# Expert rows gathered in two phases per tile, the v rows by token, summed in four column strips

### What is the reference?

```python
def peer(xn, wq, subkeys, u, v):
    ...
    q = (xt @ wq).reshape(t, PEER_HEADS, 2, PEER_DKEY // 2)
    sc = jnp.einsum('thcd,hcnd->thcn', q, subkeys).astype(jnp.float32)
    sv, si = lax.top_k(sc, PEER_TOPK)
    cand = (sv[:, :, 0, :, None] + sv[:, :, 1, None, :]).reshape(t, PEER_HEADS, PEER_TOPK * PEER_TOPK)
    best, bi = lax.top_k(cand, PEER_TOPK)
    i1 = jnp.take_along_axis(si[:, :, 0], bi // PEER_TOPK, axis=-1)
    i2 = jnp.take_along_axis(si[:, :, 1], bi % PEER_TOPK, axis=-1)
    eidx = (i1 * PEER_NKEYS + i2).reshape(t, PEER_HEADS * PEER_TOPK)
    gate = jax.nn.softmax(best, axis=-1).reshape(t, PEER_HEADS * PEER_TOPK).astype(xn.dtype)
    n_c = t // PEER_CHUNK

    def chunk(args):
        xc, ec, gc = args
        h = jnp.einsum('td,tkd->tk', xc, u[ec])
        a = gc * jax.nn.gelu(h)
        return jnp.einsum('tk,tkd->td', a, v[ec])
```

### What does the change do?

The expert table is read as 32,768 rows of 4 KB, u at even places and v at odd ones; the indices are doubled for it. For each tile a first phase gathers 128 times one u row per token, into six slots, and VectorE makes the dots. Gelu and gate then run once for the 128 x 128 block, and the block and the indices (plus one) are transposed. In a second phase each gather fetches the 128 v rows of one token, into eight slots of their own. The token's 128 coefficients stand in one column of 63 otherwise zero ones, and a window of 32 of these columns is the weight matrix: the product lands in the token's row of one 32-partition strip of `acc`. Four tokens, one per strip, make a group, and each half of 512 columns is a matmul. VectorE no longer adds v rows. The front of the next tile is planned from two groups before the second phase on. The loops are written out.

```diff
@@ -47,13 +47,14 @@
 EPS = 1e-6
 NEG = -1e30
 GELU_C = float(np.sqrt(2.0 / np.pi))
-RING = 8
+UR, VR = 6, 8
 GRP = 4
-GPE = 3
-ITERS = KTOT // RING
+NG = KTOT // GRP
+QUARTER = KTOT // 4
+ZSLOTS = 2 * QUARTER
 SLOTS = 4
 WQ_SLOTS = 7
-KEYS = 5
+KEYS = 4
 
 
...
@@ -81,6 +82,12 @@
 def half_at(t, i):
 
     return i if t % 2 == 0 else 1 - i
+
+
+def token_at(m):
+
+
+    return QUARTER * (m % 4) + m // 4
 
 
...
@@ -118,8 +125,7 @@
 
 def later_topk(n):
 
-    half = 3 * PH // 2
-    return GAPS - half + n if n < half else GAPS + (n - half) * 3 // 2
+    return 19 + n * 14 // 24
 
 
...
@@ -168,7 +174,7 @@
     put(15, "pe", "x2_turn")
     put(16, "act", "x2_turned")
     put(16, "dve", "x2_scale")
-    step = 1 if topk is first_topk else 2
+    step = 1
     for h in range(PH):
         put(17 + step * h, "act", "pq_out", h)
...
+    last = topk(3 * PH - 1) + 1
+    put(last, "dve", "idx_odd")
+    put(last, "pe", "idx_turn")
+    put(last, "act", "idx_turned")
     return plan
 
...
@@ -212,16 +222,28 @@
     done = [("place", 0), ("gates", 0)]
     ahead = [{e: [(0, s) for s in gap[e]] for e in engines} for gap in first[:START]]
     ahead.append({"pe": [], "act": [], "dve": [(0, s) for s in done]})
-    inside = [[{e: [] for e in engines} for _ in range(GAPS)] for _ in range(TILES)]
+    inside = [[{e: [] for e in engines} for _ in range(2 * NG)] for _ in range(TILES)]
     for t in range(TILES):
-        for gap in range(GAPS):
+        inside[t][NG + NG // 4 - 1]["act"].append((t, ("spread", 2)))
+        inside[t][NG + NG // 2 - 1]["act"].append((t, ("spread", 3)))
+        if t:
+            inside[t][1]["dve"].append((t - 1, ("finish",)))
+            inside[t][2]["dve"].append((t - 1, ("final_norm",)))
+    for g, gap in enumerate(first[START:]):
+        for e in engines:
+            inside[0][g][e] += [(0, s) for s in gap[e] if s not in done]
+    for t in range(1, TILES):
+        for g, gap in enumerate(plan):
+            at = NG - LEAD + g
             for e in engines:
-                own = first[START + gap] if t == 0 else plan[GAPS + gap]
-                inside[t][gap][e] += [(t, s) for s in own[e] if t or s not in done]
-                if t < TILES - 1:
-                    inside[t][gap][e] += [(t + 1, s) for s in plan[gap][e]]
-    for t in range(1, TILES):
-        inside[t][1]["dve"].append((t - 1, ("final_norm",)))
+                inside[t - 1 + at // (2 * NG)][at % (2 * NG)][e] += [(t, s) for s in gap[e]]
+    for t in range(TILES):
+        own = {"dve": [("gelu_poly",), ("gelu_gate",)], "pe": [("a_turn",)],
+               "act": [("gelu_tanh",), ("a_turned",), ("spread", 0), ("spread", 1)]}
+        for e in engines:
+            steps = inside[t][NG - 1][e]
+            at = sum(s[0] in ("turned", "values") for _, s in steps)
+            steps[at:at] = [(t, s) for s in own[e]]
     return ahead, inside
 
...
@@ -285,7 +311,9 @@
         x_banks = [z[:, i, :] for z in (turn, att_ps, acc, wide) for i in range(2)]
 
 
-        ring = sb("ring", [P, RING, 2 * D])
+        flat = sb("ring", [P, (UR + VR) * D + (ZSLOTS + 1) * 32])
+        ring = flat[:, 0:(UR + VR) * D].rearrange("p (s d) -> p s d", d=D)
+        zbuf = flat[:, (UR + VR) * D:(UR + VR) * D + (ZSLOTS + 1) * 32]
         w_out = sb("w_out_sb", [P, DC, D])
         xh = sb("xh", [P, 2, D])
...
@@ -352,16 +380,13 @@
         idx = sb("idx", [P, 2, KTOT], U32)
         gate = sb("gate", [P, 2 * KTOT])
 
-        ph = sb("ph", [P, 2, GRP])
-        pt1 = sb("pt1", [P, GRP])
-        pt2 = sb("pt2", [P, GRP])
-        pt3 = sb("pt3", [P, GRP])
-        pth = sb("pth", [P, 2, GRP])
-        pa = sb("pa", [P, 2, GRP])
-        diag = sb("diag", [P, GPE, P])
-
-
-        flat = ring[:, :, :].rearrange("p a b -> p (a b)")
+        ph = sb("ph", [P, KTOT])
+        pt = sb("pt", [P, KTOT])
+        idxf = pt
+        aT = sb("aT", [P, P])
+        idxT = sb("idxT", [P, 2, P], U32)
+
+
         xs = flat[:, 0:4096].rearrange("p (t d) -> p t d", t=TILES)
 
...
@@ -558,21 +586,31 @@
                     pool.wait_ge(sq_added, c)
                     nc.gpsimd.tensor_tensor(sqsum, sqsum, sqc[:, c % 2, :], ALU.add).then_inc(sq_added, 1)
 
+            wait_full(pool, wide_full, WIDE["vcc"])
+            nc.gpsimd.memset(zbuf, 0.0).then_inc(z_zero, 1)
+
+            table = A["uv"].rearrange("e (two d) -> (e two) d", two=2)
             for t in range(TILES):
                 for k in range(KTOT):
                     n = t * KTOT + k
                     if k % TOPK == 0:
                         pool.wait_ge(idx_ready, t * PH + k // TOPK + 1)
-                    if n >= RING:
-                        group, j = n // GRP - 2, n % GRP
-                        if j < GPE:
-                            pool.wait_ge(combined, GPE * group + j + 1)
-                        else:
-                            pool.wait_ge(vcombined, group + 1)
+                    if n >= UR:
+                        pool.wait_ge(h_ready, n - UR + 1)
                     nc.gpsimd.indirect_dma_start(
-                        out=ring[:, n % RING, :], out_offset=None, in_=A["uv"],
+                        out=ring[:, n % UR, :], out_offset=None, in_=table,
                         in_offset=bass.IndirectOffsetOnAxis(ap=idx[:, t % 2, k:k + 1], axis=0),
-                    ).then_inc(landed[n % RING], 16)
+                    ).then_inc(u_landed[n % UR], 16)
+                wait_read(pool, turn_free, TURN[("idx", t)])
+                for m in range(P):
+                    n = t * P + m
+                    q = token_at(m)
+                    if n >= VR:
+                        pool.wait_ge(v_used, n - VR + 1)
+                    nc.gpsimd.indirect_dma_start(
+                        out=ring[:, UR + n % VR, :], out_offset=None, in_=table,
+                        in_offset=bass.IndirectOffsetOnAxis(ap=idxT[:, t % 2, q:q + 1], axis=0),
+                    ).then_inc(v_landed[n % VR], 16)
 
         CONSTS = 14
...
@@ -726,37 +764,34 @@
 
                     evac(("ps", t, i), keys_s[:, i % KEYS, :, :].rearrange("p c n -> p (c n)"),
                          scale=rstd_2[:, t % 2:t % 2 + 1], cols=2 * P)
+                elif name == "idx_turned":
+                    use = TURN[("idx", t)]
+                    wait_full(act, turn_full, use)
+                    nc.scalar.activation(idxT[:, t % 2, :], turn[:, use % 2, 0:P],
+                                         ACT.Copy).then_inc(turn_free[use % 2], 1)
+                elif name == "gelu_tanh":
+                    act.wait_ge(poly_ready, t + 1)
+                    nc.scalar.activation(pt[:], pt[:], ACT.Tanh, scale=GELU_C).then_inc(tanh_ready, 1)
+                elif name == "a_turned":
+                    use = TURN[("a", t)]
+                    wait_full(act, turn_full, use)
+                    nc.scalar.activation(aT[:], turn[:, use % 2, 0:P], ACT.Copy).then_inc(turn_free[use % 2], 1)
+                    wait_read(act, turn_free, use)
+                elif name == "spread":
+                    if t == 0 and i == 0:
+                        act.wait_ge(z_zero, 1)
+                    if 4 * t + i >= 2:
+                        act.wait_ge(v_used, QUARTER * (4 * t + i - 1))
+                    slots = zbuf[:, 0:32 * ZSLOTS].rearrange("p (h c j w) -> p h c j w", h=2, c=8, j=4)
+                    nc.scalar.activation(slots[:, i % 2, :, :, 31],
+                                         aT[:, :].rearrange("p (j c) -> p c j", j=4)[:, 8 * i:8 * i + 8, :],
+                                         ACT.Copy).then_inc(spread, 1)
                 elif name == "best_exp":
                     act.wait_ge(bdiff_ready, t * PH + i + 1)
                     nc.scalar.activation(bexp[:, i % 2, :], bdiff[:], ACT.Exp,
                                          accum_out=bsum[:, i % 2:i % 2 + 1]).then_inc(bexp_ready, 1)
 
-            def group(i, q, first=False):
-
-                act.wait_ge(gelu_step, 10 * i + 5 * q + 3)
-                nc.scalar.activation(pth[:, q, :], pt3[:], ACT.Tanh, scale=GELU_C).then_inc(tanh_ready, 1)
-                act.wait_ge(gelu_step, 10 * i + 5 * q + 5)
-                for j in range(GPE):
-                    if not first:
-                        act.wait_ge(combined, 2 * GPE * i + GPE * q + j + 1 - GPE)
-                    nc.scalar.activation(diag[:, j, :], ident[:], ACT.Copy,
-                                         scale=pa[:, q, j:j + 1]).then_inc(diag_ready, 1)
-
-            def last_group():
-
-                i, q = TILES * ITERS - 1, 1
-                for part, (lo, hi) in enumerate(((0, GPE), (GPE, GRP))):
-                    act.wait_ge(gelu_step, 10 * i + 5 * q + 5 * part + 3)
-                    nc.scalar.activation(pth[:, q, lo:hi], pt3[:, lo:hi], ACT.Tanh, scale=GELU_C).then_inc(tanh_ready, 1)
-                    if part == 0:
-                        act.wait_ge(gelu_step, 10 * i + 5 * q + 5)
-                        for j in range(GPE):
```

(214 more changed lines are left out.)

### What did one profiled run look like?

How to read it: one execution, slowest core, us unless ns; L and a number is a source line. 1 busy time by engine, 2 the same in 40 slices (tenths; PEclk the granted TensorE clock), 3 DMA queues, 4 the chain that set the end, 5 groups by cost and what they waited for, 6 DMA issues and landing times.

```text
span 1737.0 us, 14724 instructions
## 1 busy us (share of the span) xinstructions
PE 1281.5 (74%) x4284; PEld 706.3 (41%) x4284; DVE 1343.8 (77%) x3433; ACT 300.9 (17%) x922; POOL 633.6 (36%) x534
## 2 busy tenths in 40 slices
PE   6999868777876767887767677887777656666666
PEld 5878634333443433443334333443444322222222
DVE  4235678999888888999788789988788787786666
ACT  4224111210111111221111112311111111111110
POOL 0000033443433434443443434444434344444442
PEclk9999979879888888998888879988888888888887
DMA  6350698989899999998999999889999899999996
GB/s 248 99 182 25 224 382 341 386 320 345 334 386 390 372 361 381 367 363 329 409 397 390 375 350 388 335 344 357 400 377 381 359 379 386 381 379 372 373 377 252
DMA packets 88554, 590.53 MB, mean 340 GB/s; under 512 B 10400, under 2 KB 11040, under 8 KB 22560
## 3 DMA queue, kind: packets, MB, share of 16 engines
q0 software_dynamic: 73728, 536.90, 78.5%
q1 hardware_dynamic: 14752, 52.76, 8.2%
HBM read 586.48 MB, written 2.10 MB: 339 GB/s over the span
## 4 chain that ended last, share of the span: by engine, by line
PE 33%; DVE 28%; DMA 27%; POOL 6%; issue 4%; ACT 2%; SPq 0%; DVEq 0%; ACTq 0%; POOLq 0%
DMA ring<-uv_dram,idx 27%; PE acc L1020 20%; DVE ring L1376 12%; POOL ring L572 6%; PE acc L806 4%; PE wide L806 3%; DVE xh L1392 2%; PE wide L979 2%; ACT diag L742 1%; ACT pth L737 1%; DVE nmax L1210 1%; PE wide L999 1%; PE wide L855 1%; DVE pt L1381 1%; DVE si L1227 1%
## 5 line engine op out<-in xcount | busy, mean ns | idle before, releaser
L1020 PE MATMUL acc<-ring,diag 128*128 128x512 f32 x1536 | 853.0, 715 | 412.6 <-ACT diag L742 412.5
L572 POOL DMA_INDIRECT ring<-uv_dram,idx x512 | 626.1, 1223 | 906.0 <-PE acc L1020 809.5
L1376 DVE CUSTOM_DVE_ANT_0 ring<-ring,xn 128x1024 f32<-128x1024 f32 x508 | 603.7, 1222 | 176.2 <-DMA ring<-uv_dram,idx 173.7
L1020 PEld LDWEIGHTS acc<-ring,diag 128*128 128x128 f32 x1536 | 342.8, 231 | 874.5 <-issue 437.3
L737 ACT ACTIVATE pth<-pt 128x4 f32<-128x4 f32 x127 | 26.1, 205 | 1049.0 <-DVE pt L1383 1049.0
L1392 DVE SCALAR_TENSOR_TENSOR xh<-ring,pa,xh 128x1024 f32<-128x1024 f32 x127 | 163.1, 1285 | 4.5
L742 ACT ACTIVATE diag<-ident,pa 128x128 f32<-128x128 f32 x381 | 125.3, 392 | 58.0 <-DVE pa L1387 58.0
L999 PEld LDWEIGHTS wide<-probs,stream 128*128 128x128 f32 x1024 | 118.8, 192 | 11.5 <-issue 11.5
L999 PE MATMUL wide<-probs,stream 128*128 128x128 f32 x1024 | 119.5, 275 | 0.0
L1093 DVE TENSOR_TENSOR w_lo<-stream,w_hi 128x1024 fp32r<-128x1024 f32 x22 | 26.8, 1222 | 44.5 <-ACT w_hi L602 44.4
L1385 DVE SCALAR_TENSOR_TENSOR pt<-pth,ph 128x4 f32<-128x4 f32 x127 | 20.6, 162 | 34.5 <-ACT pth L737 34.5
(11 more groups left out here) (206 smaller groups left out, 1129.6 us busy)
## 6 DMA issues: line engine op xcount, KB each, us to landing
stream<-wq_dram SPq DMA_DIRECT2D x43, 512.0 KB, 8.6
stream<-wpack_dram SPq DMA_DIRECT2D x30, 512.0 KB, 4.1
ring<-uv_dram,idx POOLq DMA_INDIRECT x512, 8.7
w_out_sb<-w_out_dram SPq DMA_DIRECT2D x2, 2048.0 KB, 8.1
ring<-x_dram SPq DMA_DIRECT2D x4, 512.0 KB, 6.6
xh<-x_dram SPq DMA_DIRECT2D x4, 512.0 KB, 10.6
out_dram<-xn SPq DMA_DIRECT2D x4, 512.0 KB, 6.3
subk<-subk_dram SPq DMA_DIRECT2D x1, 1024.0 KB, 9.3
```

Of the source, the lines that this page charges most:

```text
L572: nc.gpsimd.indirect_dma_start(out=ring[:, n % RING, :], out_offset=None, in_=A["uv"], in_offset=bass.IndirectOffsetOnAxis(ap=idx[:, t % 2 ...
L1020: ins = nc.tensor.matmul(acc[:, half, :], diag[:, j, :], ring[:, q * GRP + j, D + half * 512:D + (half + 1) * 512], start=start and j == 0 ...
L1376: v.tensor_tensor_reduce(ring[:, s, 0:D], ring[:, s, 0:D], xt, 1.0, 0.0, ALU.mult, ALU.add, ph[:, q, j:j + 1]).then_inc(h_ready, 1)
```

### What were the times without the change?

| | |
|---|---|
| measured time, median of 3 runs | 1741.94 us (1741.5 to 1749.14) |
| span of the profiled execution | 1737.0 us |
| TensorE busy | 1281.5 us (74%) |
| VectorE busy | 1343.8 us (77%) |
| ScalarE busy | 300.9 us (17%) |
| GpSimd busy | 633.6 us (36%) |
| DMA, mean over the span | 340 GB/s, 590.53 MB |
| share of the chain that ended last | PE 33%, DVE 28%, DMA 27%, POOL 6% |

### What did the forecast say?

It took GpSimd's issues, delayed by dots, to bound u phases and the DMA engines v phases: 4 x (211 + 185) plus 30 and 15 is about 1630 us; with 213 ahead and some 20 behind, about 1860 us, range 1730 to 2080.

### What happened to the run time?

Change in run time: +10.7%.

| | before | after |
|---|---|---|
| measured time, median | 1745.45 us (1741.5 to 1749.14) | 1934.04 us (1918.89 to 1941.14) |
| ratio | | 1.107 (95% interval 1.102 to 1.112) |
| span of the profiled execution | 1737.0 us | 1939.4 us |
| first to last gather issued | 213.3 to 1711.4 us | 214.1 to 1920.7 us |

The account below looks back on a forecast made before the run.

Parts of the forecast that it names:

- Term of the u phases: Four u phases: gathers delayed by running dots, 1.65 us each, 211 us a phase, plus 30 us for the first tile's top-k.
- Term of the v phases: Four v phases: DMA engines need about 1.33 us per 0.52 MB gather, with query weights about 185 us a phase.
- The strips overlap: TensorE's v sum: 1,024 matmuls of 32 columns in four strips, well hidden if overlapping; if not, above 2050 us.
- Twice as many issues cost time: GpSimd issues gathers one by one: 1,024 instead of 512, 1.24 us per free issue, 1,270 us for all.
- The way to the faster side: All gathers: issues fall between dots, run at 1.33 us, about 1420 us with query weights, end near 1670 us; faster 0.14.
- The 15 us put down for turning between phases: Changes between u and v phases: an allowance of 15 us in the sum of about 1630 us.

### Why was the prediction right, and which step missed?

The prediction said 1860 us, slower; 1934.04 us was measured (ratio 1.107), inside its range of 1730 to 2080 us. **The main cause of the slowdown is that the v rows had only eight slots, so that GpSimd stood still for 262.5 us until matmuls freed one.** With the same two phases and the same 14 slots, but shared by u and v gathers, that wait was 60.0 us and the kernel took 1704.84 us, 0.976 (0.973 to 0.979) of the kernel before. Sharing the slots is worth 229 us; the two phases with shared slots are faster than the kernel before.

- *Term of the u phases: 211 us each, 1.65 us per gather, plus 30 us for the first tile's top-k.* The sum was 874 us, measured 824.8 us (239.9, 199.2, 188.6, 197.1). The reason was right: an issue that meets a running dot waits until the dot ends. With only half the columns in each dot the mean issue fell from 1.13 to 0.98 us in the third tile's u phase and the kernel from 1934 to 1822 us. Only the size was a little too large, 1.47 to 1.56 us per gather in place of 1.65 in the later three phases; the first was 45 us longer than their mean, not 30. The Trainium skill, "SBUF — State Buffer", section "SBUF: two separate sides", describes such an exclusive hold between a VectorE operation with two SBUF inputs and a GpSimd operation that reads SBUF. The trace agrees as to the issues, which took up to 1.99 us instead of 0.94; it does not show the reverse, since the dots went on 1.15 us apart while an issue ran.
- *Term of the v phases: 185 us each.* **This is the step that failed**: measured 223.7, 219.7, 220.3 and 218.2 us, 881.9 us against 740 us. The prediction priced a gather by what it costs the DMA engines, 1.33 us from their busy share, and never laid out the loop from a slot's gather to its release. That loop is 3.7 us for four issues, 6.4 us until the last of the four has landed, 3.6 us for the group's matmuls and 0.2 us to the next issue: 13.96 us for eight gathers. With the slots shared, the v phases took 175.5, 175.4, 178.2 and 159.4 us; the last is 1.245 us per gather, so 1.33 us was not even a floor. With half of the matmuls left out and eight slots, the loop was 11.72 us and the last v phase 196.3 us, so TensorE's time is part of it. How the rest divides between the time to landing and the release of four slots at once was not tested.
- *The strips overlap.* They do: the eight matmuls of a group (16 records in the trace) took 1.93 us at a granted clock of 1.00. Six of full width (12 records) took 5.42 us before at the same clock, so eight would take about 7.2 us (an estimate). The prediction set 1,024 matmuls of the code beside 1,536 of the page; counted alike, 1,536 records became 2,048, and they still fell from 853.0 to 336.5 us. The Trainium skill, "TensorE: Matmul & The Clock Gate", section "Part 3: Packing small matmuls — row/col tiling", gives 2.38 times for three column strips; here four give about 3.7 times, by that estimate. The 1.93 us followed an idle gap of 1.47 us; after one of 7.05 us a group took 3.60 us at a granted clock of 0.52. Those are the two levels of 2.4 and 1.2 GHz; behind the long gap as many matmuls took 1.67 us more, and that time is in the loop.
- *Twice as many issues cost time.* Right: in the order of before, with two gathers of 4 KB rows in place of one of 8 KB rows, the kernel took 1836.28 us against 1750.19 us. Rows of 4 KB as such were no limit, since gathers of them moved 409 GB/s with shared slots.
- *The way to the faster side, gathers at 1.33 us throughout and 1670 us.* That was not what the changed kernel did, but with shared slots it came near: 1468 us from the first to the last gather, 1.43 us each, though for another reason than the one named. It was the slots of the v phases, not gaps between dots: of 239 us saved between the first and the last gather 193 us lie in the v phases, and the u phases still took 223.8, 183.8, 187.0 and 184.5 us.

The two errors, 49 us too much for the u phases and 142 us too little for the v phases, partly cancelled. With its error in the v phases alone the forecast would have been near 2000 us, so it was luck that the two worked against each other. The 15 us put down for turning between phases lie within the phases and were not seen apart.

The whole difference then reads as a chain of kernels: 1750 us before; 1836 us with two gathers per slot in the old order; 1706 us with two phases and shared slots (one execution each), where the v gathers run beside no dots (mean issue 0.96 us) and no slot waits for both a dot and a matmul; 1934 us with the slots split six to eight. The middle step changes more than one thing at once, and which of them gives its 130 us was not taken apart.

### What carries over to other kernels?

When a change splits a ring of buffers, write down the loop of one slot (issues, landing, use, release) and divide it by the slots: if that is longer than the pace of the issues, it sets the time, whatever the busy shares say. Two phases that never need their buffers at once should share them. And count the issues of GpSimd when gathers are halved: each has a fixed cost, and it grows when VectorE is always in a two-input operation, as in the dots here (up to 1.99 us instead of 0.94).

### What did the runs show of the hardware?

- A busy share of the DMA engines near 1 was no sign of their limit: the u phase of the third tile stood at 0.98 with 364 GB/s, and went to 1.01 with 399 GB/s when only the dots were halved; the last v phase with shared slots moved 409 GB/s. The Trainium skill, "SBUF — State Buffer", section "Summary: rules for kernel authors", says to use about 358 GB/s in estimating transfers between HBM and SBUF; the 409 GB/s measured over 159 us is above it, and the measurement decides.
- Rows of 4 KB need not be slower than rows of 8 KB: 409 GB/s over the last v phase with shared slots, where the kernel before moved 374 GB/s on average from 680 to 1020 us.
- The time from issue to landing says little by itself: its median was 6.1 us in the slow v phases and 9.1 us in the faster ones with shared slots. That 14 slots let more gathers stand in the queue is a likely reason, not one that was tested.
